# Attention heads of a hybrid encoder layer: the two branches in opposite halves of the TensorE array, one activation table for exp and ln, modulation vectors as rows

## The chip, the cores and the metric

The kernel runs on one core of a Trainium2 chip. The metric is the device time of one execution in microseconds (us): 1634.52 us is the median of three runs of the kernel before (1634.29 to 1636.72).

## The reference: what is computed

One layer of an encoder over 512 tokens of width 1024, all in float32. A conditioning vector `c` gives six modulation vectors (`mod = c @ w_ada + b_ada`). The layer then has two parts:

```
h    = rms_norm(x) * (1 + sc_m) + sh_m
q,k,v of two branches = h @ w_in                 # 8 heads of width 64 in each branch
stick-breaking:  z = q k^T / 8 (keys before the query only), sp = softplus(z)
                 between = sum of sp over the keys between key and query
                 o_sb = exp(log_sigmoid(z) - between) @ v
chunk attention: z = q k^T / 8 + rel_bias,  o_ca = softmax(z) @ v
mixed = (sigmoid(gate_sb) * (o_sb @ w_sb) + sigmoid(gate_ca) * (o_ca @ w_ca)) @ w_out
x    = x + gt_m * rms_norm(mixed)
x    = x + gt_f * rms_norm(top-4-of-32 mixture of experts(x))
```

## The kernel before, in words

Each engine runs one instruction list written out by hand; semaphores tie the lists together. The program has four stages: six projections (`job(0)` to `job(5)`, TensorE), the attention heads, the merge (gates, branch products and the output projection, eight more jobs), and the experts. Weights of the first three come in 1 MB chunks through SyncE's queue into four `raw` slots. ScalarE rounds each chunk to `w_hi` (`split_hi`, L807), VectorE subtracts to get `w_lo` (`split_lo`, L1096; `stream_one`, L1132, does the next chunk in line), and TensorE multiplies in three passes (`three`, L1612).

Before the heads TensorE reduces the partial sums of four modulation vectors over the partitions: 32 products of a 128x128 block of `mod_acc` with a column of ones, one result column each (L1692). ScalarE copies the columns, TensorE turns them (L1766), ScalarE stores them to memory as rows.

One round of the loop over heads (L1747) is on TensorE:

1. stick scores (L1754), each of four blocks followed by a triangular mask (L1756); `zs_ok`
2. the outputs of the head before: `attend_ca` (L1708), then `attend_sb` (L1719), 64 output rows each, in opposite halves of the array's columns
3. chunk scores (L1769), from the same 64 partitions as the stick scores; `zc_ok`
4. `gate_beside`: 24 full matmuls of an unrelated gate projection (L1614 to L1616), which give the other engines time
5. the running sum of softplus: 20 matmuls with `neg_tri` and `neg_ones` (L1780), after `sp_hi` and `sp_lo`; `stick_ok`
6. ten transposes of the softmax (L1790); `p_turned`

ScalarE in a round: Abs, Exp, Ln in two halves (L889 to L892), copies of the outputs of the head before (`take_outputs`, L869), `sp_hi` (L906), Exp of the softmax (L910), and after the sums the stick weights (L916, `a_ok`) and the copy `pT` (L918, `pT_ok`). Ln and Exp stand in different activation tables here, so each round loads two. VectorE: `sp` in halves (L1215), bias and maximum (L1223), `sp_lo` (L1230), division (L1235), the gate's bias (L1239). GpSimd loads the bias tile `rel` of the next head and issues four 1 MB copies that fill the experts' result rows (L663).

The scores of a head overwrite the PSUM banks that the stick weights of the head before are read from: `a_ok` of head h-1 releases the scores of head h. In heads 4 to 7 the gate uses job 7; the first half of its product (k = 0 to 3) needs the chunk that VectorE splits in head 2, the second half (k = 4 to 7) the chunk that VectorE splits in head 4.

Of the kernel before, what the change touches and what calls it, by code (L numbers as in the profile page):

```python
# [13 lines left out]
P = 128  # L14
# [119 lines left out]
def trunk_layer(nc, x, c, w_ada, b_ada, g_pre_mix, g_post_mix, w_in, rel_tiles, w_branch_sb, w_branch_ca,  # L134
                w_gate, b_gate, w_out, g_pre_ffn, g_post_ffn, w_router, b_router, w_e1, b_e1, w_e2, b_e2, out):
    ctx = ExitStack()
    with ctx:
# [31 lines left out]
        mod_row = keep("mod_row", [4 * KT, P])  # L169
# [219 lines left out]
        mod_turned = sem("mod_turned")  # L389
# [227 lines left out]
        def _(pool):  # L617
# [12 lines left out]
            step(pool.memset(ones[:, :], 1.0))  # L630
            step(pool.memset(tri_f[:, :], 0.0))
# [46 lines left out]
            pool.wait_ge(mod_stored, 16)  # L678
# [119 lines left out]
        def _(act):  # L798
# [20 lines left out]

            act.wait_ge(mod_zero, 1)  # L820
# [45 lines left out]
            act.wait_ge(mod_out, 2)  # L866
# [10 lines left out]

            for h in range(HEADS):
# [8 lines left out]
                if h >= 1:  # L887
                    act.wait_ge(sp_ok, 2 * h)
# [4 lines left out]
                if h >= 1:  # L893
                    take_outputs(h - 1)
                else:

                    act.wait_ge(mod_turned, 1)
                    act.copy(mod_row[:, :], ps[0:4 * KT, 6, 0:P]).then_inc(mod_taken, 1)
                    act.wait_ge(mod_taken, 2)
                    act.dma_start(mod_d[0:1, CW:3 * CW].rearrange("o (n p) -> (o n) p", p=P),  # L900
                                  mod_row[:, :]).then_inc(mod_stored, 16)
# [23 lines left out]
            act.copy(o_ca_hi[:, :, :], q_ca[:, :, :]).then_inc(o_hi_ok, 1)  # L925
            act.wait_ge(pre_taken, HEADS)
# [19 lines left out]
            act.copy(hT_hi[:, 0:4, :], mix[:, 0:4, :]).then_inc(mix_hi_ok, 1)  # L946
            split_job(N_PROJ + N_MERGE)
# [41 lines left out]
            act.sem_inc(xTe_ok, 1)  # L989
            act.wait_ge(top_ok, 1)  # L990
            act.activation(r_w[:, :, :], logit[:, :, :], ACT.Exp).then_inc(top_exp, 1)


# [68 lines left out]
            act.activation(small[:, 95:96], eps[:, 0:1], ACT.Sqrt)  # L1062
# [24 lines left out]
        def _(dve):  # L1087
# [119 lines left out]
            dve.wait_ge(bg_in, 16)  # L1207
            for h in range(HEADS):
                if h in (2, 4, 5):
                    stream_one()  # L1210
                if h >= 1:
                    dve.wait_ge(stick_ok, h)
                for n, half in enumerate(HALVES):
                    dve.wait_ge(soft_ok, 2 * h + n + 1)
                    dve.scalar_tensor_tensor(out=sp[:, half], in0=psf[:, half], scalar=0.0, in1=soft[:, half],  # L1215
# [815 lines left out]
```

## Time and profile before

| | |
|---|---|
| median of three runs | 1634.52 us |
| profiled execution | 1638.62 us, of which the span from first to last instruction is 1637.0 us |
| TensorE busy | 1508.7 us (92%) |
| VectorE, ScalarE, GpSimd busy | 400.4, 333.8, 186.4 us |
| mean granted TensorE clock | 0.964 |
| modulation and heads, L1692 to the first merge job | 177.30 to 360.88 us |

Times are microseconds from the first instruction. PE is TensorE, PEld its weight loads, DVE VectorE, ACT ScalarE, POOL GpSimd, SP SyncE. A float32 matmul stands as two records. "Idle before" is the engine's wait just ahead of an instruction, with what ended it. The clock is a share of 2.4 GHz: 1.00 is that level, 0.50 is 1.2 GHz, values between are means over a stretch with both.

### The profile page before, as it was taken

To read this page: it belongs to the slowest core of one execution; us is meant where nothing else is said; L and a number is where in the kernel's file an instruction comes from. 1 tells how busy PE (TensorE), PEld (TensorE's weight loads), DVE (VectorE), ACT (ScalarE), POOL (GpSimd) and SP (SyncE) were. 2 spreads that over 40 slices of the span, in tenths; PEclk is the share of its full clock that TensorE was granted. 3 is DMA by queue.
4 is the path that set the end of the run, shared out by engine and by line. 5 is a ranking of instruction groups with operands and counts; after the bars stand their busy time and mean duration, and the time that the engine had idled before them with its cause. 6 is when DMAs were issued, how large, how long until landed. Compare 5 with 4: busy or idle time off the path is not lost.

```text
span 1637.0 us, 33371 instructions
## 1 busy us (share of the span) xinstructions
PE 1508.7 (92%) x13704; PEld 792.5 (48%) x13704; DVE 400.4 (24%) x601; ACT 333.8 (20%) x425; POOL 186.4 (11%) x308
## 2 busy tenths in 40 slices
PE   2999999999998799999999898898998999999973
PEld 2788766668887234444433343243333343443431
DVE  6854143333456500100100100010001011010105
ACT  4322376763232100110100000000101010010111
POOL 2000011100021100110110111101101011010103
PEclk9999799999997899999999999999999999999987
DMA  9875177722276679999999999999999999999966
GB/s 346 318 271 189 44 244 244 244 91 96 96 306 258 244 277 390 395 395 405 396 407 407 406 400 404 406 406 397 407 407 414 405 406 415 407 418 404 384 231 257
DMA packets 122211, 533.50 MB, mean 326 GB/s; under 512 B 18769, under 2 KB 29961, under 8 KB 85873
## 3 DMA queue, kind: packets, MB, share of 16 engines
q1 hardware_dynamic: 94640, 459.32, 71.1%
q0 software_dynamic: 14528, 62.06, 11.1%
q10 hardware_dynamic: 12978, 11.17, 2.0%
q8 instruction: 50, 0.82, 0.2%
q14 instruction: 15, 0.12, 0.0%
HBM read 516.35 MB, written 44.45 MB: 343 GB/s over the span
## 4 chain that ended last, share of the span: by engine, by line
PE 77%; DMA 15%; SPq 2%; DVE 2%; issue 1%; ACT 1%; ACTq 0%; POOL 0%; DVEq 0%; POOLq 0%
PE ps L1911 29%; PE ps L1937 15%; DMA ring_b<-in_w_e 13%; PE ps L1614 7%; PE ps L1616 6%; PE ps L1615 6%; SPq L548 2%; PE ps L1754 2%; PE ps L1951 1%; PE ps L1780 1%; PE ps L1894 1%; PE ps L1708 1%; PE ps L1769 1%; DMA raw<-in_w_ada 1%; PE ps L1959 1%
## 5 line engine op out<-in xcount | busy, mean ns | idle before, releaser
L1911 PE MATMUL ps<-raw,xT_e 128*32 128x512 f32 x2720 | 305.6, 599 | 24.3 <-DMA raw<-in_w_e 24.3
L1937 PE MATMUL ps<-ring_d,hidT 128*32 128x256 f32 x5440 | 304.0, 382 | 2.2 <-DMA ring_d<-in_w_e 2.0
L1551 DVE TENSOR_SCALAR gate_c<-ps 128x512 f32<-128x512 f32 (+2 forms) x32 | 27.7, 866 | 901.7 <-PE ps L1911 900.1
L1937 PEld LDWEIGHTS ps<-ring_d,hidT 128*32 128x32 f32 x5440 | 173.4, 110 | 125.9 <-issue 11.1
L1911 PEld LDWEIGHTS ps<-raw,xT_e 128*32 128x32 f32 x2720 | 83.2, 110 | 229.6 <-issue 184.8
L1911 PE MATMUL ps<-ring_b,xT_e 128*32 128x512 f32 x1408 | 159.0, 593 | 9.1 <-DMA ring_b<-in_w_e 9.1
L1911 PE MATMUL ps<-ring_c,xT_e 128*32 128x512 f32 x1312 | 148.3, 593 | 7.9 <-DMA ring_c<-in_w_e 7.9
L997 ACT COPY xT_e<-ps 128x512 f32<-128x512 f32 (+2 forms) x32 | 23.2, 725 | 608.9 <-PE ps L1951 608.9
L1614 PE MATMUL ps<-hT_hi,w_hi 128*128 128x512 f32 x256 | 103.1, 403 | 4.9 <-DVE hT_lo L1196 4.9
L731 POOL DMA_DIRECT2D brow<-bias_parts x64 | 34.9, 545 | 620.3 <-PE ps L1923 619.2
L1616 PE MATMUL ps<-hT_hi,w_lo 128*128 128x512 f32 x256 | 102.1, 399 | 0.0
L1615 PE MATMUL ps<-hT_lo,w_hi 128*128 128x512 f32 x256 | 101.8, 398 | 0.0
L1911 PEld LDWEIGHTS ps<-ring_b,xT_e 128*32 128x32 f32 x1408 | 43.6, 110 | 118.6 <-issue 89.5
L1911 PEld LDWEIGHTS ps<-ring_c,xT_e 128*32 128x32 f32 x1312 | 40.8, 110 | 110.1 <-issue 83.0
L1101 DVE TENSOR_TENSOR w_lo<-raw,w_hi 128x2048 fp32r<-128x2048 f32 x28 | 64.0, 2291 | 102.8 <-ACT w_hi L812 99.1
L1018 ACT COPY y_out<-ps 128x512 f32<-128x512 f32 (+2 forms) x32 | 23.2, 725 | 285.9 <-PE ps L1937 285.9
L725 POOL DMA_DIRECT2D brow<-bias_parts x66 | 41.2, 624 | 249.9 <-PE ps L1894 204.9
L812 ACT CAST w_hi<-raw 128x2048 fp32r<-128x2048 f32 x28 | 53.2, 1910 | 75.7 <-PE ps L1616 59.1
L1614 PEld LDWEIGHTS ps<-hT_hi,w_hi 128*128 128x128 f32 x256 | 49.1, 192 | 16.5 <-issue 5.3
L1111 DVE SCALAR_TENSOR_TENSOR mod_acc<-raw,c_col,mod_acc 128x2048 f32<-128x2048 f32 x23 | 54.0, 2350 | 11.9 <-DMA raw<-in_w_ada 10.7
L1615 PEld LDWEIGHTS ps<-hT_lo,w_hi 128*128 128x128 f32 x256 | 49.2, 192 | 10.9
L1616 PEld LDWEIGHTS ps<-hT_hi,w_lo 128*128 128x128 f32 x256 | 49.2, 192 | 10.8
(347 smaller groups left out, 1507.4 us busy)
## 6 DMA issues: line engine op xcount, KB each, us to landing
raw<-in_w_e SPq DMA_DIRECT2D x128, 1024.0 KB, 19.2
ring_d<-in_w_e SPq DMA_DIRECT2D x128, 1024.0 KB, 22.7
ring_b<-in_w_e SPq DMA_DIRECT2D x66, 1024.0 KB, 26.0
ring_c<-in_w_e SPq DMA_DIRECT2D x62, 1024.0 KB, 23.6
raw<-in_w_ada SPq DMA_DIRECT2D x24, 1024.0 KB, 8.3
raw<-in_w_in SPq DMA_DIRECT2D x12, 1024.0 KB, 6.6
raw<-in_w_gate SPq DMA_DIRECT2D x8, 1024.0 KB, 5.2
expert_rows<-y_out ACTq DMA_DIRECT2D x52, 96.0 KB, 8.1
```

Of the source, the lines that this page charges most:

```text
L548: sp_.dma_start(dst, src).then_inc(ring_full[slot], 16)
L725: pool.dma_start(brow1[4 * part:4 * part + 4, :].bitcast(F32).rearrange("g (t n) -> g t n", t=2), bias1_d[part, bass.ds(e, 1), :].rearrang ...
L731: pool.dma_start(brow2[4 * part:4 * part + 4, :].bitcast(F32), bias2_d[part, bass.ds(e, 1), :].rearrange("o (g n) -> (o g) n", g=4)).then_ ...
L812: act.copy(w_hi[:, spl_slot, :], raw[:, raw_slot, :]).then_inc(hi_ready, 1)
L1101: dve.tensor_tensor(w_lo[:, spl_slot, :], raw[:, raw_slot, :], w_hi[:, spl_slot, :].bitcast(F32), ALU.subtract).then_inc(chunk_read, 1)
L1111: dve.scalar_tensor_tensor(out=mod_acc[:, q, :], in0=raw[:, n % NRAW, :], scalar=c_col[:, k:k + 1], in1=mod_acc[:, q, :], op0=ALU.mult, op ...
L1614: mm(out_, a_hi, b_hi, start=start, stop=False, skip_group_check=True)
L1615: mm(out_, a_hi, b_lo, start=False, stop=False, skip_group_check=True)
L1616: return mm(out_, a_lo, b_hi, start=False, stop=stop, skip_group_check=True)
L1754: mm(psf[:, a:a + n], k_sb[r, p, i * P:(i + 1) * P], q_sb[r, p, i * P:S], start=i < 3, stop=False, skip_group_check=True)
L1911: ins = mm(ps[LANE * g:LANE * g + LANE, u, :], xT_e[:, c_, LANE * u:LANE * u + LANE], w[:, :, g * 256:(g + 1) * 256], start=False, stop=la ...
L1937: ins = mm(ps[LANE * g:LANE * g + LANE, 4 + u // 2, u % 2 * 256:u % 2 * 256 + 256], h_k[:, 2 * u + k % 2, LANE * (k // 2):LANE * (k // 2) ...
```

## The change

- **Scores.** The stick scores of head h and the chunk scores of head h^1 (the neighbour in the pair) are issued in turn, from opposite 64-partition halves; the four masks follow in one piece. The banks of both are written at the round's start, so `a_ok` and `pT_ok` of the head before are both waited for there.
- **Outputs.** `attend` issues both branches' output matmuls in turn, in opposite column halves.
- **Gate.** 18 of the 24 matmuls of `gate_beside` stay ahead of the running sums, six come after the transposes. The bias addition moves to the start of VectorE's next round.
- **ScalarE.** One table set that has Abs, Exp and Ln is loaded ahead of the heads; no loads in the rounds. The outputs of the head before are taken after the softmax's Exp. `pT` is copied by VectorE.
- **VectorE.** Bias and maximum come ahead of `sp`; `sp_lo` is done in halves; `stream_one` of heads 2, 4 and 5 moves from the round's start to behind the division; then comes the copy `pT`. `sp`, `sp_lo` and `soft` share one buffer, `pT` gets its own.
- **Modulation.** Eight matmuls with a 32-column selector as the stationary operand give rows of 512; ScalarE copies and stores them in two transfers, and one later transfer of 4096 single values brings them back as columns.

The other table sets (square root, sigmoid, exp) are loaded by hand where they were loaded automatically.

```diff
+        sp_lo = at("sp_lo", [P, SC], F32R, Da.pos)
+        sp = at("sp", [P, SC], F32, Da.pos)
         soft = Da("soft", [P, SC])
-        sp_lo = at("sp_lo", [P, SC], F32R, Da.pos)
-        sp = Da("sp", [P, SC])
         sp_hi = Da("sp_hi", [P, SC], F32R)
+        mod_row = at("mod_row", [P, S], F32, Da.pos)
         stick = Da("stick", [P, SC])
-        pT = at("pT", [P, SC], F32, Da.pos)
+        pT = Da("pT", [P, SC])
         zb = Da("zb", [P, SC])
         rel = Da("rel", [P, S])
         gates_sb = at("gates_sb", [P, KT, S], F32, limit - KT * S * 4)
...
                     pool.wait_ge(rel_used, h)
-                pool.dma_start(rel[:, :], rel_tiles[h]).then_inc(rel_in, 16)
+                pool.dma_start(rel[:, :], rel_tiles[h ^ 1]).then_inc(rel_in, 16)
                 pool.wait_ge(rel_in, 16 * (h + 1))
...
-            act.copy(mod_col[:, :], ps[:, 3, 0:4 * KT]).then_inc(mod_taken, 1)
+            act.wait_ge(mod_out, 1 + LANES)
+            act.copy(mod_row[:, :], ps[:, 3, :]).then_inc(mod_taken, 1)
+            act.wait_ge(mod_taken, 1)
+            for r in range(2):
+                act.dma_start(mod_d[0, CW:3 * CW].rearrange("(g n) -> g n", n=2 * S)[:, r * S:(r + 1) * S],
+                              mod_row[r:r + 3 * LANE + 1:LANE, :]).then_inc(mod_stored, 16)
             def take_outputs(h):
                 r, p = DH * (h % 2), h // 2
+                c = DH - r
                 act.wait_ge(oc_ok, h + 1)
-                act.copy(q_ca[r:r + DH, p, :], ps[DH - r:2 * DH - r, 6, :]).then_inc(oc_taken, 1)
+                act.copy(q_ca[c:c + DH, p, :], ps[c:c + DH, 6, :]).then_inc(oc_taken, 1)
...
+            act.preload_act_table_set("natural_log_exp_and_others")
...
                     split_job(N_PROJ + 2, (0,))
                 act.wait_ge(zs_ok, h + 1)
                 if h >= 1:
-                    act.wait_ge(sp_ok, 2 * h)
+                    act.wait_ge(stick_ok, h)
                 step(act.activation(soft[:, :], psf[:, 0:SC], ACT.Abs))
                 step(act.activation(soft[:, :], soft[:, :], ACT.Exp, scale=-1.0))
                 for half in HALVES:
                     act.activation(soft[:, half], soft[:, half], ACT.Ln, bias=1.0).then_inc(soft_ok, 1)
...
                 if h >= 1:
                     act.wait_ge(stick_ok, h)
                 for n, half in enumerate(HALVES):
...
                     ins = act.activation(zq, zq, ACT.Exp, bias=small[:, 84 + i:85 + i],
                                          accum_out=small[:, 88 + i:89 + i])
                 ins.then_inc(exp_ok, 1)
+                if h >= 1:
+                    take_outputs(h - 1)
+                else:
+                    act.wait_ge(mod_stored, 32)
+                    act.dma_start(mod_col[:, :], mod_d[0, CW:3 * CW].rearrange("(k p) -> p k", p=P),
+                                  allow_slow_non_contiguous=True).then_inc(mod_col_in, 16)
                 act.wait_ge(stick_ok, h + 1)
-                if h >= 1:
-                    act.wait_ge(os_ok, h)
                 act.activation(stick[:, :], psf[:, 0:SC], ACT.Exp).then_inc(a_ok, 1)
-                act.wait_ge(p_turned, h + 1)
-                act.copy(pT[:, :], psf[:, 3 * 512:3 * 512 + SC]).then_inc(pT_ok, 1)
...
             dve.wait_ge(bg_in, 16)
+            def take_gate(h):
+                dve.wait_ge(pre_ok, h + 1)
+                dve.tensor_scalar(gates_sb[:, h, :], ps[:, 7, :], bg_col[:, h:h + 1], None,
+                                  ALU.add).then_inc(pre_taken, 1)
+
             for h in range(HEADS):
-                if h in (2, 4, 5):
-                    stream_one()
                 if h >= 1:
-                    dve.wait_ge(stick_ok, h)
...
+                    take_gate(h - 1)
                 dve.wait_ge(zc_ok, h + 1)
                 dve.wait_ge(rel_masked, h + 1)
-                if h >= 1:
-                    dve.wait_ge(oc_ok, h)
                 for i in range(NT):
...
                 ins.then_inc(rel_used, 1)
                 dve.wait_ge(rel_used, h + 1)
                 dve.tensor_scalar(small[:, 84:88], small[:, 80:84], -1.0, None, ALU.mult).then_inc(zb_ok, 1)
-                dve.wait_ge(sp_hi_ok, 2 * h + 2)
-                dve.tensor_tensor(sp_lo[:, :], sp[:, :], sp_hi[:, :].bitcast(F32), ALU.subtract).then_inc(sp_lo_ok, 1)
+                if h >= 1:
+                    dve.wait_ge(stick_ok, h)
+                for n, half in enumerate(HALVES):
+                    dve.wait_ge(soft_ok, 2 * h + n + 1)
+                    dve.scalar_tensor_tensor(out=sp[:, half], in0=psf[:, half], scalar=0.0, in1=soft[:, half],
+                                             op0=ALU.max, op1=ALU.add).then_inc(sp_ok, 1)
+                for n, half in enumerate(HALVES):
+                    dve.wait_ge(sp_hi_ok, 2 * h + n + 1)
+                    dve.tensor_tensor(sp_lo[:, half], sp[:, half], sp_hi[:, half].bitcast(F32), ALU.subtract
+                                      ).then_inc(sp_lo_ok, 1)
                 dve.wait_ge(exp_ok, h + 1)
                 step(dve.reciprocal(small[:, 92:96], small[:, 88:92]))
                 for i in range(NT):
                     zq = zb[:, QOFF[i]:QOFF[i] + QWID[i]]
                     ins = dve.tensor_scalar(zq, zq, small[:, 92 + i:93 + i], None, ALU.mult)
                 ins.then_inc(p_ok, 1)
-
...
+                if h in (2, 4, 5):
+                    stream_one()
+                if h >= 1:
+                    dve.wait_ge(oc_ok, h)
+                dve.wait_ge(p_turned, h + 1)
+                dve.tensor_copy(pT[:, :], psf[:, 3 * 512:3 * 512 + SC]).then_inc(pT_ok, 1)
+            take_gate(HEADS - 1)
             stream_one()
...
             pe.wait_ge(chunk_read, N_ADA_END)
-            for n in range(4 * KT):
...
+            for r in range(2):
+                for g in range(LANES):
+                    n = (2 * g + r) * S
+                    ins = mm(ps[LANE * g:LANE * g + LANE, 3, :], one_col[:, r, :],
+                             mod_acc[:, 1 + n // CW, n % CW:n % CW + S], start=r == 0, stop=r == 1,
+                             skip_group_check=True)
+                    if r == 1:
+                        ins.then_inc(mod_out, 1)
             pe.wait_ge(const_r, 2)
-            def attend_ca(h):
...
+            def scores(h):
+
+                r = slice(DH * (h % 2), DH * (h % 2) + DH)
+                c, p = slice(DH - r.start, 2 * DH - r.start), h // 2
+
+                def stick_scores(i):
+                    a, n = SOFF[i], SWID[i]
+                    return mm(psf[:, a:a + n], k_sb[r, p, i * P:(i + 1) * P], q_sb[r, p, i * P:S],
+                              start=i < 3, stop=False, skip_group_check=True)
+
+                def soft_scores(i):
+                    a, n = 1536 + QOFF[i], QWID[i]
+                    return mm(psf[:, a:a + n], q_ca[c, p, i * P:(i + 1) * P], k_ca[c, p, 0:n],
+                              start=i > 0, stop=True, skip_group_check=True)
+
+                if h >= 1:
+                    pe.wait_ge(a_ok, h)
+                    pe.wait_ge(pT_ok, h)
+                else:
+                    pe.wait_ge(proj_taken, N_PROJ)
+                    pe.wait_ge(mod_taken, 1)
+                for i in range(NT):
+                    stick_scores(i)
+                    ins = soft_scores(NT - 1 - i)
+                ins.then_inc(zc_ok, 1)
+                for i in range(NT):
+                    ins = mm(psf[:, SOFF[i]:SOFF[i] + P], ident_b[:, :], mask_b[:, :], start=False, stop=False,
+                             skip_group_check=True)
+                ins.then_inc(zs_ok, 1)
+
+            def attend(h):
+
+                r, c, hc = DH * (h % 2), DH - DH * (h % 2), h ^ 1
                 pe.wait_ge(pT_ok, h + 1)
...
                 pe.wait_ge(a_ok, h + 1)
                 if h >= 1:
+                    pe.wait_ge(os_taken, h)
                     pe.wait_ge(oc_taken, h)
                 for i in range(NT):
-                    ins = mm(ps[r:r + DH, 6, i * P:S], v_sb[:, i, h * DH:(h + 1) * DH],
...
+                    soft_ = mm(ps[c:c + DH, 6, i * P:S], v_ca[:, i, hc * DH:(hc + 1) * DH],
+                               pT[:, SOFF[i]:SOFF[i] + SWID[i]], start=i == 0, stop=i == NT - 1,
+                               skip_group_check=True)
+                    stick_ = mm(ps[r:r + DH, 6, i * P:S], v_sb[:, i, h * DH:(h + 1) * DH],
+                                stick[:, SOFF[i]:SOFF[i] + SWID[i]], start=i == 0, stop=i == NT - 1,
+                                skip_group_check=True)
+                soft_.then_inc(oc_ok, 1)
+                stick_.then_inc(os_ok, 1)
+
+            def gate_beside(h, k0, k1):
                 j, b = N_PROJ + h // 4, h % 4
                 if h >= 1:
                     pe.wait_ge(pre_taken, h)
                 cols = slice(b * P, (b + 1) * P)
-                for c_ in range(2):
+                for k in range(k0, k1):
+                    c_, k4 = k // 4, k % 4
                     m = job_chunks(j) + c_
-                    pe.wait_ge(hi_ready, m + 1)
-                    pe.wait_ge(chunk_read, raw_chunks(j)[c_][0] + 1)
+                    if k4 == 0:
+                        pe.wait_ge(hi_ready, m + 1)
+                        pe.wait_ge(chunk_read, raw_chunks(j)[c_][0] + 1)
                     wh = w_hi[:, m % NSPL, :].rearrange("p (k n) -> p k n", k=4)
                     wl = w_lo[:, m % NSPL, :].rearrange("p (k n) -> p k n", k=4)
-                    for k4 in range(4):
...
+                    ins = three(ps[:, 7, :], wh[:, k4, cols], wl[:, k4, cols], hT_hi[:, k, :], hT_lo[:, k, :],
+                                k == 0, k == KT - 1)
+                if k1 == KT:
+                    ins.then_inc(pre_ok, 1)
+                    if b == 3:
+                        pe.wait_ge(pre_ok, h + 1)
+                        pe.sem_inc(chunk_used, 2)
...
             for h in range(HEADS):
-                r, p = slice(DH * (h % 2), DH * (h % 2) + DH), h // 2
+                scores(h)
                 if h >= 1:
...
-                gate_beside(h)
+                    attend(h - 1)
+                gate_beside(h, 0, 6)
                 pe.wait_ge(sp_hi_ok, 2 * h + 2)
-                pe.wait_ge(sp_lo_ok, h + 1)
+                pe.wait_ge(sp_lo_ok, 2 * h + 2)
...
                         ins = pe.transpose(psf[:, o:o + P], zb[:, q:q + P], ident[:, :])
                 ins.then_inc(p_turned, 1)
-            attend_ca(HEADS - 1)
-            attend_sb(HEADS - 1)
+                gate_beside(h, 6, KT)
+            attend(HEADS - 1)
```

TensorE, between the scores of head 1 and what follows, before (`q_sb,k_sb` are stick scores, `k_ca,q_ca` chunk scores, `pT` and `stick` the outputs of head 0):

```order
L1754 MATMUL ps<-q_sb,k_sb 128x128
L1756 MATMUL ps<-mask_b,ident_b 128x128
L1708 MATMUL ps<-pT,v_ca 64x512 [waits mod_taken,pT_ok]
L1708 MATMUL ps<-pT,v_ca 64x384
L1708 MATMUL ps<-pT,v_ca 64x256
L1708 MATMUL ps<-pT,v_ca 64x128
L1719 MATMUL ps<-stick,v_sb 64x512 [waits a_ok]
L1719 MATMUL ps<-stick,v_sb 64x384
L1719 MATMUL ps<-stick,v_sb 64x256
L1719 MATMUL ps<-stick,v_sb 64x128
L1769 MATMUL ps<-k_ca,q_ca 128x512
L1769 MATMUL ps<-k_ca,q_ca 128x384
```

The same place now, from the end of the scores on:

```order
L1728 MATMUL ps<-q_sb,k_sb 128x128
L1733 MATMUL ps<-k_ca,q_ca 128x128
L1747 MATMUL ps<-mask_b,ident_b 128x128 x4
L1760 MATMUL ps<-pT,v_ca 64x512 [waits a_ok,pT_ok]
L1763 MATMUL ps<-stick,v_sb 64x512
L1760 MATMUL ps<-pT,v_ca 64x384
L1763 MATMUL ps<-stick,v_sb 64x384
L1760 MATMUL ps<-pT,v_ca 64x256
L1763 MATMUL ps<-stick,v_sb 64x256
L1760 MATMUL ps<-pT,v_ca 64x128
L1763 MATMUL ps<-stick,v_sb 64x128
```

The chunk scores moved from behind the outputs into the scores, and both pairs alternate.

VectorE, where the round of head 3 ends and that of head 4 begins, before (`w_lo` is the chunk that the second half of the gate of heads 4 to 7 needs):

```order
L1239 TENSOR_SCALAR gates_sb<-ps,bg_col 128x512 [waits pre_ok]
L1101 TENSOR_TENSOR w_lo<-raw,w_hi 128x2048 [waits chunk_used,hi_ready]
L1215 SCALAR_TENSOR_TENSOR sp<-ps,soft 128x640 [waits soft_ok,stick_ok]
L1215 SCALAR_TENSOR_TENSOR sp<-ps,soft 128x640 [waits soft_ok]
L1223 ISA zb,small<-ps,rel 128x128 [waits oc_ok,rel_masked,zc_ok]
```

VectorE in the round of head 4 now, from `sp_lo` on:

```order
L1243 TENSOR_TENSOR sp_lo<-sp,sp_hi 128x640 [waits sp_hi_ok] x2
L1246 RECIPROCAL small<-small 128x4 [waits exp_ok]
L1249 TENSOR_SCALAR zb<-zb,small 128x128 [waits dve_step]
L1249 TENSOR_SCALAR zb<-zb,small 128x256
L1249 TENSOR_SCALAR zb<-zb,small 128x384
L1249 TENSOR_SCALAR zb<-zb,small 128x512
L1110 TENSOR_TENSOR w_lo<-raw,w_hi 128x2048 [waits chunk_used,hi_ready]
L1256 COPY pT<-ps 128x1280 [waits p_turned,oc_ok]
```

The split of that chunk moved from the round's first instruction to behind the division (`exp_ok` of the same head), ahead of the copy `pT`. On TensorE the matmul of k = 4 in head 4 still waits for it, ahead of the running sums.

## Rows read from the trace of the kernel before

**Rows 1.** The page: span, and the chain by engine.

```profile
span 1637.0 us, 33371 instructions
...
PE 77%; DMA 15%; SPq 2%; DVE 2%; issue 1%; ACT 1%; ACTq 0%; POOL 0%; DVEq 0%; POOLq 0%
```

**Rows 2.** Windows by head: length; PE, PEld, DVE, ACT, POOL; clock; DMA share; GB/s.

```profile
177.30:188.10 10.80, 10.80 (x65) 10.79 (x64) 0.00 (x0) 1.86 (x1) 0.00 (x0) 0.63 0.00 0
188.10:211.14 23.04, 22.83 (x75) 14.73 (x75) 6.87 (x18) 12.98 (x21) 2.66 (x6) 0.66 0.17 58
211.14:232.34 21.20, 20.98 (x91) 13.60 (x91) 6.99 (x18) 13.50 (x21) 2.79 (x6) 0.92 0.66 214
...
293.26:312.86 19.60, 19.38 (x90) 13.06 (x90) 9.22 (x19) 15.31 (x22) 2.69 (x6) 1.00 0.84 281
...
356.95:360.88 3.93, 3.93 (x17) 1.88 (x17) 0.00 (x0) 0.58 (x1) 0.00 (x0) 1.00 0.00 0
sum 183.58, PE 180.13 PEld 120.51 DVE 62.46 ACT 116.67 POOL 18.76; mean PE 18.01 PEld 12.05 DVE 6.25 ACT 11.67 POOL 1.88
```

**Rows 3.** Windows inside heads 0 and 1, same columns.

```profile
188.10:203.90 15.80, 15.80 (x32) 8.64 (x33) 3.43 (x12) 9.13 (x11) 0.00 (x0) 0.50 0.01 2
...
214.90:218.30 3.40, 3.40 (x10) 1.33 (x10) 0.00 (x0) 3.08 (x3) 0.00 (x0) 0.60 1.08 328
```

**Rows 4.** Chain of head 5: start us, us, what.

```profile
293.26 1.12 PE ps L1754 x2
...
296.91 1.86 PE ps L1708 x5
...
300.77 2.35 PE ps L1769 x8
...
308.83 2.72 PE ps L1780 x20
311.57 1.25 ACT stick L916
```

**Rows 5.** Timeline of ACT in head 5: start us, us, engine, line, operation.

```profile
296.95 1.24 ACT L889 ACTIVATE soft<-ps 128x1280 f32<-128x1280 f32 x1 [0.83 <-PE ps L1756]
...
299.51 1.28 ACT L892 ACT_TABLE_LOAD   x1
300.80 1.36 ACT L892 ACTIVATE soft<-soft 128x640 f32<-128x640 f32 x2
...
303.28 1.36 ACT L906 CAST sp_hi<-sp 128x640 fp32r<-128x640 f32 x2
...
305.95 0.40 ACT L910 ACTIVATE zb<-zb,small 128x128 f32<-128x128 f32 x1
```

**Rows 6.** Timeline of DVE in head 5.

```profile
296.15 2.29 DVE L1101 TENSOR_TENSOR w_lo<-raw,w_hi 128x2048 fp32r<-128x2048 f32 x1 [5.21 <-ACT w_hi L812]
301.64 1.56 DVE L1215 SCALAR_TENSOR_TENSOR sp<-ps,soft 128x640 f32<-128x640 f32 x2 [3.19 <-ACT soft L892]
...
305.00 1.48 DVE L1230 TENSOR_TENSOR sp_lo<-sp,sp_hi 128x1280 fp32r<-128x1280 f32 x1
...
308.49 1.27 DVE L1235 TENSOR_SCALAR zb<-zb,small 128x128 f32<-128x128 f32 x4
309.68 0.75 DVE L1239 TENSOR_SCALAR gates_sb<-ps,bg_col 128x512 f32<-128x512 f32 x1
```

**Rows 7.** Experts: one chunk in the timeline of PE, and weight loads by line.

```profile
544.69 2.78 PE L1911 MATMUL ps<-ring_c,xT_e 128*32 128x512 f32 x24
...
L1911 PEld LDWEIGHTS ps<-ring_c,xT_e 128*32 128x32 f32 x1312 | 40.8, 110 | 110.1 <-issue 83.0 <-DMA ring_c<-in_w_e 26.9
```

**Rows 8.** DMA issues: xcount, KB each, median us to landing.

```profile
rel<-in_rel_bias POOLq DMA_DIRECT2D x8, 256.0 KB, 3.1
...
expert_rows<-in_x POOLq DMA_DIRECT2D x27, 9.2
...
g_col<-in_g_pre_ffn POOLq DMA_DIRECT2D x1, 4.0 KB, 17.5
```

More of the change, by code:

```diff
@@ L168, in trunk_layer @@
         mod_col = keep("mod_col", [P, 4 * KT])
-        mod_row = keep("mod_row", [4 * KT, P])
+        one_col = keep("one_col", [P, 2, LANE])
         c_col = keep("c_col", [P, KT])
@@ L388, in trunk_layer @@
         mod_out = sem("mod_out")
[L389 removed]
+        mod_col_in = sem("mod_col_in")
         mod_taken = sem("mod_taken")
@@ L1059, in _ @@
             rows_out(nb - 1, LOW, LOW * nb + low_row - LOW, EC * nb)
-            act.activation(small[:, 95:96], eps[:, 0:1], ACT.Sqrt)
+            act.preload_act_table_set("sqrt_and_others")
             def first_choice(t):
@@ L1207, in _ @@
             dve.wait_ge(bg_in, 16)
+            def take_gate(h):
+                dve.wait_ge(pre_ok, h + 1)
+                dve.tensor_scalar(gates_sb[:, h, :], ps[:, 7, :], bg_col[:, h:h + 1], None,
+                                  ALU.add).then_inc(pre_taken, 1)
             for h in range(HEADS):
-                if h in (2, 4, 5):
-                    stream_one()
                 if h >= 1:
-                    dve.wait_ge(stick_ok, h)
-                for n, half in enumerate(HALVES):
-                    dve.wait_ge(soft_ok, 2 * h + n + 1)
-                    dve.scalar_tensor_tensor(out=sp[:, half], in0=psf[:, half], scalar=0.0, in1=soft[:, half],
-                                             op0=ALU.max, op1=ALU.add).then_inc(sp_ok, 1)
+                    take_gate(h - 1)
                 dve.wait_ge(zc_ok, h + 1)
                 dve.wait_ge(rel_masked, h + 1)
-                if h >= 1:
-                    dve.wait_ge(oc_ok, h)
                 for i in range(NT):
@@ L1236, in _ @@
                 ins.then_inc(p_ok, 1)
-                dve.wait_ge(pre_ok, h + 1)
-                dve.tensor_scalar(gates_sb[:, h, :], ps[:, 7, :], bg_col[:, h:h + 1], None,
-                                  ALU.add).then_inc(pre_taken, 1)
+                if h in (2, 4, 5):
[5 more added lines that the diff above has]
+            take_gate(HEADS - 1)
             stream_one()
@@ L1690, in _ @@
             pe.wait_ge(chunk_read, N_ADA_END)
-            for n in range(4 * KT):
-                ins = mm(ps[:, 3, n:n + 1], mod_acc[:, 1 + n // (2 * KT), (n % (2 * KT)) * P:(n % (2 * KT) + 1) * P],
-                         ones[:, 0:1], start=True, stop=True, skip_group_check=True)
-            ins.then_inc(mod_out, 1)
-            pe.wait_ge(const_r, 2)
-            def attend_ca(h):
-                r = DH - DH * (h % 2)
-                pe.wait_ge(pT_ok, h + 1)
-                if h == 0:
-                    pe.wait_ge(mod_taken, 2)
-                else:
-                    pe.wait_ge(os_taken, h)
-                for i in range(NT):
-                    ins = mm(ps[r:r + DH, 6, i * P:S], v_ca[:, i, h * DH:(h + 1) * DH],
-                             pT[:, SOFF[i]:SOFF[i] + SWID[i]], start=i == 0, stop=i == NT - 1,
-                             skip_group_check=True)
-                ins.then_inc(oc_ok, 1)
@@ L1715, in attend_sb @@
+            def attend(h):
+                r, c, hc = DH * (h % 2), DH - DH * (h % 2), h ^ 1
+                pe.wait_ge(pT_ok, h + 1)
                 pe.wait_ge(a_ok, h + 1)
                 if h >= 1:
+                    pe.wait_ge(os_taken, h)
                     pe.wait_ge(oc_taken, h)
                 for i in range(NT):
-                    ins = mm(ps[r:r + DH, 6, i * P:S], v_sb[:, i, h * DH:(h + 1) * DH],
-                             stick[:, SOFF[i]:SOFF[i] + SWID[i]], start=i == 0, stop=i == NT - 1,
-                             skip_group_check=True)
@@ L1747, in _ @@
+                if k1 == KT:
[3 more added lines that the diff above has]
+                        pe.sem_inc(chunk_used, 2)
             for h in range(HEADS):
-                r, p = slice(DH * (h % 2), DH * (h % 2) + DH), h // 2
+                scores(h)
                 if h >= 1:
-                    pe.wait_ge(a_ok, h)
-                for i in range(NT):
-                    a, n = SOFF[i], SWID[i]
-                    mm(psf[:, a:a + n], k_sb[r, p, i * P:(i + 1) * P], q_sb[r, p, i * P:S],
-                       start=i < 3, stop=False, skip_group_check=True)
-                    ins = mm(psf[:, a:a + P], ident_b[:, :], mask_b[:, :], start=False, stop=False,
-                             skip_group_check=True)
@@ L1758, in _ @@
-                ins.then_inc(zs_ok, 1)
-                if h >= 1:
-                    attend_ca(h - 1)
-                    attend_sb(h - 1)
-                else:
-                    pe.wait_ge(proj_taken, N_PROJ)
-                    pe.wait_ge(mod_taken, 1)
-                    pe.transpose(ps[0:4 * KT, 6, 0:P], mod_col[:, :], ident[:, :]).then_inc(mod_turned, 1)
-                for i in (3, 2, 1, 0):
-                    a, n = 1536 + QOFF[i], QWID[i]
-                    ins = mm(psf[:, a:a + n], q_ca[r, p, i * P:(i + 1) * P], k_ca[r, p, 0:n],
-                             start=i > 0, stop=True, skip_group_check=True)
```

31 lines of the change are left out of this document (10 added, 21 removed).

## The prediction

> **What bounds the kernel now.** I read the page first: 77% of the chain that ended last is TensorE [rows 1]. Next come the windows by head, to see whether that holds where the change is: in head 5 TensorE is busy for 19.38 of 19.60 us at clock 1.00 [rows 2]. Head 0 takes 23.04 us at a mean clock of 0.66, and its first 15.8 us run at 0.50, the 1.2 GHz level, behind 10.8 us of one-column matmuls [rows 2, 3]. Head 1 takes 21.20 us; 3.4 us of it have a clock of 0.60 [rows 2, 3]. Of heads 1 to 7 four look like head 1, three like head 5. Then the chain of head 5: stick scores, outputs, chunk scores, gate, running sums, all on TensorE, and only then 1.25 us of ScalarE (the stick weights) until the next scores [rows 4]. ScalarE's table loads are visible in its timeline [rows 5], but TensorE has other work meanwhile. So a round is the sum of TensorE's work, and a change gains there by shortening TensorE until the line Abs, Exp, Ln, sp, sums on the other engines becomes the longer one. From the modulation to the end of the last outputs it is 183.58 us in all [rows 2]. The merge takes its operands from the heads and its weights through slots that TensorE frees, so I let all that follows move along whole.
>
> **Modulation.** 10.80 us go [rows 2]. Eight matmuls in 32-column groups come, 16 records of 512 columns. An expert chunk has 24 such records in 2.78 us [rows 7], so 1.9; without overlap 16 x 0.56 = 9.0 (a record of 512 stick columns [rows 4]). I take 2.1. Head 0's scores now wait for ScalarE's copy of 512 columns: 1280 take 1.24 [rows 5], so 0.5 to 1.24, taken 0.75. Together 2.9. The one table load, 1.28 us [rows 5], lies beside head 0's scores. The transfer back as columns moves 4096 single values; 4 KB of such took 17.5 us [rows 8], so 17.5 to 70 us as an estimate, while the router, its reader, comes behind all heads and the merge: nothing. GpSimd's three small memsets lie at the program's start beside the first weight transfers: nothing, at most 1 us if uncovered.
>
> **A round, from the start of the scores.** The chunk scores alone take 2.35 us [rows 4]; both branches side by side take 2.35 at best, 4.7 one after the other. No row of before has two row halves at once; the nearest, the experts' column groups, overlap nearly fully [rows 7], so 2.45. Today the stick scores start at 293.26 and Abs at 296.95 [rows 4, 5], 3.69 us, hence 1.34 for four masks that each stand alone between scores. In one piece they cost between 0.34 (one of them) and 1.34; I take 0.6. Abs then starts at 3.05.
>
> From Abs to Ln it is 2.56 us without the load [rows 5]. The first `sp` starts 0.84 after Ln, and both halves take 1.56 [rows 5, 6]: 4.96 after Abs. The second `sp_hi` adds 0.7 (half of 1.36 [rows 5]), the second `sp_lo` 0.8 (half of 1.48 [rows 6] and its start): 6.6 after Abs with handovers, so the sums may start at 9.65.
>
> TensorE meanwhile: 3.05, then the paired outputs, between 2.35 (one branch's columns) and 3.93 as now [rows 2], taken 2.45; then 18 gate matmuls. Today's 24 fill the time from 303.12 to 308.83 [rows 4], 5.71, so 4.3. That ends at 9.8, so both lines meet. Sums 2.72 [rows 4]: 12.5. The softmax's Exp starts after `sp_hi` at 8.75 and needs 3.81 until the division ends (305.95 to 309.76 [rows 5, 6]): 12.55. Transposes: the sums of head 5 end at 311.55, the next scores start at 312.86, 0.22 of it idle [rows 2, 4], so 1.1; I take 1.2, to 13.8. The `pT` copy of 1280 columns on VectorE is between 1.48 (`sp_lo`, the same columns) and 1.9 (0.75 for 512 from PSUM, scaled) [rows 6]; I take 1.55, to 15.4. The stick weights (12.5 to 13.8) and the last six gate matmuls (to 15.2) end before. Eight handovers of about 0.06 add 0.5: a round of 15.9 us, 8 x 15.9 = 127.2. If the gate no longer covered ScalarE's line, each us missing would count eightfold.
>
> **Heads 2 and 5.** VectorE's chunk split, 2.29 us [rows 6], now runs from 12.6 to 14.9, ahead of the `pT` copy, which ends at 16.5 in place of 15.4: 1.1 each, 2.2.
>
> **Head 4.** The split moved behind the division, but TensorE needs it at k = 4 of the gate, ahead of the sums. TensorE stands from 3.05 + 2.45 + 2.9 = 8.4 to 14.9, 6.5 us. Then six matmuls 1.4, sums 2.72, transposes 1.2, copy 1.55, handovers 0.5: 22.3. After such a pause I expect a stretch at 1.2 GHz, as in head 0 [rows 3]: 1.7 more, 24.0, which is 8.1 over a plain round. Nothing hides it.
>
> **Clock.** A head with a slow stretch costs 21.20 - 19.60 = 1.6 us [rows 2]. None to all eight could have one: 0 to 12.8. Denser scores speak for fewer than today's four, new short waits against; I take two, 3.2.
>
> **Sum.** 2.9 + 127.2 + 2.2 + 8.1 + 3.2 + 2.45 (last outputs) = 146.05, so 183.58 - 146.05 = 37.5 less. The profiled execution took 1638.62, which gives 1601.1; it lies 4.1 above the median of the runs, 1634.52, which gives 1597.0. Transfers: the bias tile is issued about 5 us into the round before and needed 2.5 us into its own, 13 us later; 3.1 us plus the fill copies' 9.2 ahead of it [rows 8] just fit.
>
> **Rivals.**
> - *Row halves take turns.* No row shows them overlapping. The scores take 4.7: 2.25 x 8 = 18.0 more, 1615.
> - *Column halves take turns.* Outputs stay at 3.93: the gate ends at 11.3, the sums at 14.0, the copy at 16.75, 1.3 later in six heads (head 0 has none, head 4 waits anyway), and 1.5 at the end: 9.5 more, 1606.5. Against it: 24 records in 2.78 us, with weight loads of 110 ns each, 2.64 in all, that lie beside the matmuls [rows 7].
> - *Both take turns.* 27.5 more: 1624.5.
> - *Smoother.* No slow stretch, head 4 back at full clock, handovers free: 3.2 + 1.7 + 4.0 less, 1588.
> - *Half clock holds, slower.* TensorE's new waits keep it at 1.2 GHz for long, as at head 0's start [rows 3]. A round has 15.1 us of TensorE work at 2.4 GHz; at head 0's mean of 0.66 that is 22.9, with 0.8 of waits 23.7, and 8 x 23.7 + 2.2 + 6.4 + 2.9 + 3.7 = 204.8: 21 more than now, 1656. It decides the sign from a mean round of 21.2, over a third of TensorE's work at the low level. Against it: gate and sums are full matmuls, and all heads but the first keep a mean of 0.92 or more today [rows 2].
>
> In the Trainium skill, page "TensorE: Matmul & The Clock Gate", section "The mechanism", a weight load passes a matmul in flight only if it goes to another row group. By that rule the output pairs, both on all 128 partitions, would load between matmuls, and the rival with column halves in turn, 1606.5, would be the likelier. The experts' groups also use all 128 partitions and hide their loads [rows 7]; the trace disagrees with the rule here, so that rival keeps its small chance.
>
> **How the numbers follow.** Forecast 0.55, smoother 0.14, column halves in turn 0.10, row halves in turn 0.10, both 0.04, half clock 0.05, something that leaves the time as it is 0.02. The forecast's own range is 1591 to 1603. With the smoother case and the two single rivals 1586 to 1616 holds nearly nine in ten. Faster by over 0.2%, about what this measurement tells from no change: 0.93; within 0.2%: 0.02; slower: 0.05.
>
> **What would show it.** Right: the modulation at about 2 us and the heads' start near 180; stick and chunk scores starting in pairs, Abs 3 us after them; rounds near 16 us with TensorE nearly filled; in head 4 a TensorE wait of about 6.5 us for `w_lo` and a round over 21 us. Wrong: scores of 4.7 us, outputs near 4, a clock under 0.8 in most rounds, a wait for the bias tile, or a merge that starts earlier without the end coming earlier.

## The result and the profile after

The changed kernel takes 1621.16 us (median of four runs, 1618.60 to 1621.56), the kernel before 1634.40 (four runs, 1631.53 to 1636.72): ratio 0.9917, 95% interval 0.9898 to 0.9935. It is faster by 13 us, where 37.5 were forecast, and its time lies 5 us above the upper end of the range.

First the windows by head of the kernel after, the answer to [rows 2] (length; busy PE, PEld, DVE, ACT, POOL; clock; DMA share; GB/s): modulation with its copy, eight rounds, last outputs.

```profile
177.87:180.60 2.73, 1.86 (x17) 0.38 (x17) 0.00 (x0) 2.45 (x2) 0.00 (x0) 1.00 0.00 0
180.60:197.25 16.65, 13.85 (x75) 11.29 (x75) 8.11 (x20) 10.04 (x16) 2.61 (x6) 0.90 0.62 206
197.25:212.65 15.40, 14.85 (x91) 11.03 (x91) 8.62 (x21) 11.46 (x18) 2.59 (x6) 1.00 0.77 223
212.65:228.64 15.99, 14.85 (x91) 11.04 (x91) 10.73 (x22) 9.96 (x18) 2.82 (x6) 1.00 0.82 280
...
244.04:267.12 23.08, 16.18 (x90) 12.03 (x91) 10.82 (x22) 13.07 (x19) 2.62 (x6) 0.85 0.98 335
...
313.97:316.35 2.38, 2.38 (x17) 1.31 (x17) 0.46 (x1) 0.00 (x1) 0.00 (x0) 1.00 0.00 0
sum 138.48, PE 123.41 PEld 91.22 DVE 75.43 ACT 86.76 POOL 18.15; mean PE 12.34 PEld 9.12 DVE 7.54 ACT 8.68 POOL 1.82
```

The stage that the change touches went from 183.58 us [rows 2] to 138.48: 45.1 us less, more than forecast. The first merge job starts at 316.35 in place of 360.88, 44.5 earlier. So the loss lies behind it, and it shows where one follows one instruction of the expert loop through both traces. VectorE's `gate_c` ends the first product of every block; these are two of the last blocks of 64 tokens in the timeline of VectorE, before:

```profile
1400.11 0.69 DVE L1551 TENSOR_SCALAR gate_c<-ps 128x512 f32<-128x512 f32 x1 [19.18 <-PE ps L1911]
1469.11 0.69 DVE L1551 TENSOR_SCALAR gate_c<-ps 128x512 f32<-128x512 f32 x1 [19.18 <-PE ps L1911]
```

and after:

```profile
1368.96 0.69 DVE L1569 TENSOR_SCALAR gate_c<-ps 128x512 f32<-128x512 f32 x1 [30.91 <-PE ps L1936]
1450.66 0.69 DVE L1569 TENSOR_SCALAR gate_c<-ps 128x512 f32<-128x512 f32 x1 [31.78 <-PE ps L1936]
```

Ahead of these two, every block comes 42.9 to 44.4 us earlier after the change, the last of them 42.9 (1376.06 before, 1333.18 after). Then VectorE waits 30.91 and 31.78 us for TensorE where it waited 19.18 twice: 11.7 + 12.6 = 24.3 us given back in two steps. All blocks behind are 18.4 us earlier, the end of the span 17.4 [rows 1].

What TensorE does in the first step is in its timeline, after:

```profile
1341.33 1.09 PE L1984 MATMUL ps<-ident,hid 128*128 128x128 f32 x8
1347.15 1.19 PE L1919 MATMUL ps<-brow,sel 8*128 8x512 f32 x2 [4.73 <-issue]
1348.27 1.92 PE L1936 MATMUL ps<-raw,xT_e 128*32 128x512 f32 x4
1352.63 1.08 PE L1936 MATMUL ps<-raw,xT_e 128*32 128x512 f32 x4 [2.43 <-issue]
```

and the same place before:

```profile
1384.21 1.09 PE L1959 MATMUL ps<-ident,hid 128*128 128x128 f32 x8
1385.23 0.73 PE L1894 MATMUL ps<-brow,sel 8*128 8x512 f32 x2
1385.89 7.07 PE L1911 MATMUL ps<-raw,xT_e 128*32 128x512 f32 x64
```

Between the transposes and the bias product TensorE stands 4.73 us, and once more 2.43 us after four matmuls; no engine and no transfer is named ("issue"). The two stops are 7.2 of the 11.7 us. The rest is slow work right behind them, at a clock of 0.58 and 0.57, mostly the 1.2 GHz level, in the windows of the kernel after:

```profile
1346.00:1352.00 6.00, 3.04 (x6) 0.68 (x7) 0.00 (x0) 0.00 (x0) 1.26 (x2) 0.58 1.02 407
1352.00:1358.00 6.00, 5.37 (x32) 1.71 (x35) 0.00 (x0) 0.00 (x0) 0.00 (x0) 0.57 0.93 344
```

The windows around the second stop, after, speak against missing weights:

```profile
1422.00:1428.00 6.00, 1.25 (x14) 0.86 (x8) 0.00 (x0) 1.60 (x2) 0.00 (x0) 0.79 1.00 390
1428.00:1434.00 6.00, 3.04 (x6) 0.69 (x7) 0.00 (x0) 0.00 (x0) 1.27 (x2) 0.50 0.65 254
1434.00:1440.00 6.00, 5.90 (x33) 1.72 (x36) 0.00 (x0) 0.00 (x0) 0.00 (x0) 0.58 0.16 30
```

The transfers still run at 390 GB/s as TensorE stops and run dry behind its stop (0.16, 30 GB/s): each load waits for a slot that TensorE has to free. The place is the jump back of this loop in TensorE's program:

```
with pe.Fori(b_pair + 2, b_low, 2) as b:
    step_of(b, BIG, LOW)        # w1_run of a LOW block comes first
    step_of(b + 1, LOW, BIG)    # ends in the transposes of the BIG block
```

It runs three times here, so it jumps back twice, and there are two stops. One line of the page's section on DMA queues (packets, MB, share) differs accordingly, before:

```profile
q8 instruction: 50, 0.82, 0.2%
```

and after:

```profile
q8 instruction: 67, 1.10, 0.3%
```

These are packets of 16 KB that carry instructions: 17 more. From 1330 to 1460 us of the changed kernel, 130 us with both jumps in them, there are 15 of them; in the same 130 us before (1370 to 1500) there is one.

### The profile page after: what moved, and what is told of

Same layout as the page of the kernel before. It is cut to its first block, busy times and chain, and to the rows that moved or that the text cites. A ratio compares the mean times of both kernels' runs of the same rounds, so it can differ in the third digit from the quotient of the medians.

```text
span 1619.6 us, 33274 instructions
## 1 busy us (share of the span) xinstructions
PE 1463.5 (90%) x13655; PEld 768.0 (47%) x13655; DVE 413.2 (26%) x617; ACT 303.1 (19%) x398; POOL 187.2 (12%) x311
## 4 chain that ended last, share of the span: by engine, by line
PE 69%; DMA 17%; DVE 5%; SPq 4%; ACT 3%; issue 3%; ACTq 0%; POOL 0%; DVEq 0%; POOLq 0%
PE ps L1936 27%; DMA ring_b<-in_w_e 15%; PE ps L1962 15%; PE ps L1632 6%; PE ps L1634 6%; PE ps L1633 6%; SPq L549 3%; PE ps L1976 1%; PE ps L1919 1%; PE ps L1805 1%; PE ps L1728 1%; DMA raw<-in_w_ada 1%; PE ps L1984 1%; PE ps L1948 1%; PE ps L1853 1%
## 5 line engine op out<-in xcount | busy, mean ns | idle before, releaser
L1936 PE MATMUL ps<-raw,xT_e 128*32 128x512 f32 x2720 | 313.1, 606 | 29.2 <-DMA raw<-in_w_e 24.0
```

Of the source, the lines that this page charges most:

```text
L1936: ins = mm(ps[LANE * g:LANE * g + LANE, u, :], xT_e[:, c_, LANE * u:LANE * u + LANE], w[:, :, g * 256:(g + 1) * 256], start=False, stop=la ...
```

## Experiments

Theory A, code loading: TensorE's program arrives in pieces of 16 KB, and a limited number of them stays at hand. Whether the pair loop fits depends on where its start lies against the pieces. The change took 91 TensorE instructions out of the program ahead of it and so moved the loop. Theory B: the weight stream sets the end, and an earlier start brings nothing. Theory C: a wait for another engine that the profile does not name. The loop has 1628 instructions, or 6.4 pieces of 256; both counts are from the built programs.

**The changed kernel, 64 instructions further on.**

```diff
-            pe.wait_ge(consts, 4)
+            for _ in range(129):
+                pe.wait_ge(consts, 4)
```

This stands at the start of TensorE's program; two such waits become one instruction.

> The changed kernel with 64 more TensorE instructions (waits on a semaphore that has long arrived) at the start of TensorE's program, where TensorE stands until 26 us; nothing else differs. Theory A, code loading: the loop over pairs of a LOW and a BIG block is longer than what TensorE holds of its program in the position that the change gave it, so each jump back stops TensorE for 12 us; 64 instructions further on it begins behind a boundary of 16 KB and takes one piece less. Then both LOW blocks behind a jump take 19.2 us from the other block's end to their own gate_c, not 30.9 and 31.8, fewer 16 KB instruction packets are seen between 1300 and 1500 us (8 in place of 21), and the time is 1621 - 24 = 1597. Theory B, the weight stream sets the end: the gaps stay, 1621. Theory C, a wait on another engine that the profile doesn't name (a bias row from GpSimd, say): the gaps stay, 1621.

Measured: 1594.28 us, ratio to before 0.9733 (0.9707 to 0.9760); 50 instruction packets. The two gaps, VectorE's waits ahead of `gate_c`:

```profile
1358.64 0.69 DVE L1569 TENSOR_SCALAR gate_c<-ps 128x512 f32<-128x512 f32 x1 [19.17 <-PE ps L1937]
1427.63 0.69 DVE L1569 TENSOR_SCALAR gate_c<-ps 128x512 f32<-128x512 f32 x1 [19.17 <-PE ps L1937]
```

With nothing but waits added, ahead of any work, both stops are gone and the kernel is 27 us faster by the medians, 30 by the two ratios. B and C fall.

**256 instructions** (513 waits in the loop above).

> As the first, but with 256 more instructions, a whole piece of 16 KB at 64 bytes each: the loop's place against the boundaries is that of the changed kernel again, while everything behind begins as much later in the program. Theory A: the two gaps of 12 us come back, 1621. If it were the delay or the mere number of instructions ahead of the loop, it would go like the kernel with 64, 1597. Theories B and C: 1621.

Measured: 1624.41, ratio 0.9926 (0.9903 to 0.9949); 68 packets; gaps of 31.15 and 29.75 us. The stops return with a whole piece, so it is the position within a piece that decides, neither the delay nor the number of instructions.

**The kernel before, 128 instructions further on.**

> The kernel before with 128 more instructions at the same place. Its TensorE program has 91 instructions more ahead of the loop than the changed one, so 128 more bring the loop's start to within some 40 instructions of where the changed kernel has it. Theory A: the kernel before now gets the two stops of 12 us at the jumps back, 1634 + 24 = 1658. Theories B and C: 1634.

Measured: 1652.21, ratio 1.0095 (1.0067 to 1.0124); 68 packets. The stops are in the kernel before too, without any of the change:

```profile
1402.91 0.69 DVE L1551 TENSOR_SCALAR gate_c<-ps 128x512 f32<-128x512 f32 x1 [27.31 <-PE ps L1912]
1480.18 0.69 DVE L1551 TENSOR_SCALAR gate_c<-ps 128x512 f32<-128x512 f32 x1 [27.46 <-PE ps L1912]
```

Each costs 8.2 us here, not the 12 expected: TensorE stands once (4.77 us in the first), not twice. By the count it has 54 instructions of the loop's first piece to run behind the jump, in place of 17, which fits but was not tested by itself.

**Where the boundary lies: 160, 192, 24 and 208 instructions.** Each was run once, and the gaps decide.

> The changed kernel with 160 more instructions at the start of TensorE's program. By the place at which TensorE stood a second time in the changed kernel (behind 17 instructions of the loop), the loop starts 239 instructions into a piece of 256 there; it has 1628 instructions. With 160 more it starts at 143 and ends at 1771, within seven pieces (1792). Code loading with these counts: no stops at the two jumps, both gaps 19.2 us, about 1594. If only the count of added instructions or the delay decides, there is no reason for it to go as with 64 and not as with 256.

> As the one with 160, but 192: the loop then starts at 175 and ends at 1803, in the eighth piece. Code loading with these counts: the stops are back, gaps of 27 to 31 us behind both jumps, 16 or more instruction packets between 1300 and 1500 us, about 1610 to 1622. Without it, or with a loop that is counted wrongly: as with 160.

> The changed kernel with 24 more instructions at the start of TensorE's program. The kernel with 192 more had no stops although the count put its loop's end 11 instructions into an eighth piece. Either the boundary lies later than I read it (17 instructions behind the loop's start in the changed kernel; it would have to be 28 to 54): then with 24 more the loop still starts ahead of it, and the stops are there, gaps near 31 us, 67 or 68 instruction packets in all, about 1620. Or the boundary was read rightly and the loop is shorter, or a few instructions in the eighth piece cost nothing: then the loop starts 7 instructions behind the boundary, no stops, 50 packets, about 1594.

> As the one with 24, but 208, between the 192 that had no stops and the place of the kernel before with 128 more, 219 by the same count, that had them. It only narrows where the stops begin: with them (67 or 68 packets, 1610 to 1622) the boundary lies 28 to 43 instructions behind the loop's start in the changed kernel, without them (50 packets, 1593) 44 to 54, if the loop's 1628 instructions count.

Measured: with 160, 1591.60 us, 50 packets, no stops; with 192, 1593.26, 50 packets, no stops; with 24, 1592.57, 49 packets, no stops; with 208, 1610.23, 68 packets, gaps of 27.71 and 26.75 us. The expectation for 192 missed. The run with 24 leaves the boundary where it was read and says that either the loop's end was counted some instructions too late or a few instructions of an eighth piece cost nothing; which of the two stays open. By the count, 11 instructions in the eighth piece are free and 27 are not. In all, the changed kernel's loop has no stops with 24, 64, 160 and 192 instructions added, and has them with 0, 208 and 256. Where they occur, some nine packets come in each pass; by the count the loop lies in eight pieces there, and in seven where there are no stops (with 192, 11 instructions into an eighth).

**Head 4's split early.** On top of the 64 instructions:

```diff
                 dve.tensor_scalar(small[:, 84:88], ...).then_inc(zb_ok, 1)
+                if h == 4:
+                    stream_one()
...
-                if h in (2, 4, 5):
+                if h in (2, 5):
                     stream_one()
```

> The changed kernel with the 64 instructions, and head 4's split of a weight chunk moved on VectorE from behind the division to behind the negated row maxima (2.29 us, where VectorE stands 1.8 us). Theory A and the stall of 6.6 us in head 4 as a loss on the path to the end: head 4's round falls from 23.1 to about 16 us, and the time is 7 less than the kernel with 64 alone, 1590. Theory B, the weight stream sets the end: no gain from an earlier start, 1621 (or as the kernel with 64 alone).

Measured: 1583.89, ratio 0.9667 (0.9637 to 0.9697). That is 10 us less than with the 64 instructions alone, where 7 were expected. Head 4's round is 15.72 us; it had 23.08 in the changed kernel and 24.60 (243.92 to 268.52) in the profile with the 64 instructions. TensorE keeps a wait of 0.50 for `sp_lo`, which the split now delays. The earlier start reaches the end, so the experts do not absorb it.

**All three splits early.**

> As the kernel with 64 instructions and head 4's early split (1583.9), with the splits of heads 2 and 5 moved to the same place too. If the 0.6 us that the rounds of heads 2 and 5 are longer than the plain ones is the split ahead of the pT copy: rounds of 15.4 in place of 16.0, 1.2 less in all, 1582.7. If the split then delays sp by 0.5 us, as it does in head 4 (15.7 against 15.4): 0.6 less in all.

Measured: 1586.89, ratio 0.9701 (0.9666 to 0.9736), not to be told from the kernel above. The rounds of heads 2, 4 and 5 are 15.7 us: the second expectation, 0.3 us gained in each of heads 2 and 5.

**Branch by branch.** The 64 instructions, and in `scores`:

```diff
                 for i in range(NT):
                     stick_scores(i)
+                for i in range(NT):
                     ins = soft_scores(NT - 1 - i)
```

The loop of `attend` is cut in the same way.

> The changed kernel with the 64 instructions ahead (1594.3 alone), and in scores and attend the matmuls of one branch all stand ahead of those of the other, where the change lets them alternate; halves, operands and counts are the same. If two halves of the array work at once only on neighbours in the queue: scores 4.7 us in place of 2.35, outputs 4.6 in place of 2.3, the two branches' records no longer in pairs; TensorE then sets the round (4.7 + 0.4 + 4.6 + 4.1 for the gate before the sums, 13.8 in place of 9.6): about 4.2 more in eight rounds (head 0 and 4 less), 20 to 34 us, 1614 to 1628. If the pairing of the matmuls brings nothing by itself, or the array finds the free half anyhow: 1594.

Measured: 1613.38, ratio 0.9874 (0.9825 to 0.9922): 19 us more than with the pairs by the medians, 23 by the two ratios. A plain round takes 18.08 us. From the first score to the masks it is 3.93 us (214.90 to 218.83), outputs 3.86; in the changed kernel 2.36 and 2.30. So the neighbourhood in the queue is worth 1.6 us each, not the 2.3 expected. The timeline of TensorE shows why:

```profile
214.90 1.95 PE L1729 MATMUL ps<-q_sb,k_sb 64*128 64x512 f32 x5 [0.35 <-DVE pT L1256]
216.48 0.69 PE L1734 MATMUL ps<-k_ca,q_ca 64*128 64x512 f32 x1
216.69 0.48 PE L1729 MATMUL ps<-q_sb,k_sb 64*128 64x256 f32 x2
217.01 0.59 PE L1734 MATMUL ps<-k_ca,q_ca 64*128 64x512 f32 x1
217.02 0.27 PE L1729 MATMUL ps<-q_sb,k_sb 64*128 64x128 f32 x1
```

L1734 stands behind every L1729 in the program, but its first record starts ahead of L1729's last ones: where the two branches meet, they still overlap.

**Two table loads in each head again.** The 64 instructions, and:

```diff
+                act.preload_act_table_set("natural_log")
                 for half in HALVES:
                     act.activation(soft[:, half], ..., ACT.Ln, bias=1.0)
...
+                act.preload_act_table_set("natural_log_exp_and_others")
                 act.wait_ge(zb_ok, h + 1)
```

> The changed kernel with the 64 instructions ahead (1594.3 alone), and in each head two table loads on ScalarE again, one ahead of the Ln and one ahead of the softmax's Exp (1.28 us each in the kernel before). As the prediction has it, the line of Abs, Exp, Ln, sp now ends where TensorE's own work does (in the changed kernel the sums wait 0.2 us for it), so the first load puts the sums 1.1 to 1.3 us later and the second the transposes by up to as much again: 8 x 1.2 = 10 to 8 x 2.3 = 18 us, 1604 to 1612. If the loads lie beside TensorE's work, as they did in the kernel before: 1594.

Measured: 1614.26, ratio 0.9879 (0.9832 to 0.9926): 20 us more by the medians, 24 by the ratios, above the 18 of the upper end. A plain round takes 18.03 us, 2.63 more, which is nearly both loads of 1.28 us in full. TensorE's waits in one round:

```profile
227.06 0.47 PE L1808 MATMUL ps<-sp_hi,neg_tri 128*128 128x512 f32 x1 [1.47 <-DVE sp_lo L1245]
231.18 1.31 PE L1818 MATMUL ps<-ident,zb 128*128 128x128 f32 x10 [1.17 <-DVE zb L1251]
```

**One table set in the kernel before.** The change's seven loads alone.

> The kernel before with the change's seven table loads alone (one set for Exp and Ln through all heads, 17 loads fewer); TensorE's program is unchanged, so the place of its loops too. If the loads lie beside TensorE's work there, as the prediction says of the kernel before: no change, 1634. If ScalarE's line counts in the kernel before as it does in the changed one (20 us for the same 16 loads): up to 20 less, 1614.

Measured: ratio 1.0008 (0.9984 to 1.0031), medians 1638.69 and 1634.09: no change. The heads' stage loses 1.4 us (178.63 to 360.80, 182.17 us), which the end does not show. The same 16 loads are worth nothing in the kernel before, where TensorE's own work is the longer line, and 20 us in the changed one, where both lines meet at the sums. The pairs are one part of what shortened TensorE's line; what the gate's six moved matmuls and VectorE's new order give by themselves was not run.

## Why the prediction missed, point by point

- **Modulation**, 2.9 with the copy: 2.73. Right.
- **Pairs.** The scores and masks, 3.05 until Abs: 2.80 (298.51 to 301.31). Outputs, 2.45: 2.30. Both rivals in which halves take turns fall. In the timeline of head 7 of the kernel after both output halves start together, and the next loads lie beside them:

```profile
301.20 0.64 PE L1760 MATMUL ps<-pT,v_ca 128*64 128x512 f32 x1
301.21 0.13 PEld L1763 LDWEIGHTS ps<-stick,v_sb 128*64 128x64 f32 x1
301.21 0.64 PE L1763 MATMUL ps<-stick,v_sb 128*64 128x512 f32 x1
301.25 0.14 PEld L1760 LDWEIGHTS ps<-pT,v_ca 128*64 128x64 f32 x1
301.26 0.14 PEld L1763 LDWEIGHTS ps<-stick,v_sb 128*64 128x64 f32 x1
```

- **The round**, 15.9: 15.40 in the plain heads. Over-sized by 0.5, which the eight handovers had been given; 8 x 0.5 = 4.0. That both lines meet at the sums was right: the gate ends 0.19 us ahead of `sp_lo` in head 7.
- **Heads 2 and 5**, 1.1 more each: 0.59. The `pT` copy then starts at 227.00, right behind the split (224.80, 2.29 us), and would otherwise have waited for the transposes anyway.
- **Head 4**, a wait of 6.5 for `w_lo` and 8.1 more: 6.56 and 7.68, as the timeline of TensorE has it:

```profile
258.62 0.77 PE L1632 MATMUL ps<-hT_hi,w_hi 128*128 128x512 f32 x1 [6.56 <-DVE w_lo L1110]
```

- **Clock**, 3.2 for two slow stretches besides head 4: one, in head 0 (0.90), 1.25. The bias tile took longer to land, 6.1 us in place of 3.1 [rows 8], and no round waited for it.
- **Sum**, 146.05: 138.48. The errors all have one sign, 7.6 us, most of it rounds and clock; the rival "smoother" had 8.9. That the heads gave 7.6 us more than the sum had made the miss smaller by as much, which is luck.
- **"I let all that follows move along whole."** This is the step that failed. 44.5 us arrive at the merge, 42.9 at the first expert block (1.3 of the difference is the gathering product L1885, 10.81 us after and 9.51 before, at a clock of 0.67 in place of 0.76), and 18.4 behind the last stop: TensorE stands for its own instructions at both jumps back of the pair loop, which costs 24.3 us with the slow work behind each stop. I had argued it from data: operands and slots. The position of the code is not among them. No rival had it, so the range could not hold it; the sign that the prediction named for its own failure, a merge that starts earlier without the end coming earlier, is seen in part: 44.5 us at the merge, 17.4 at the end.
- With the loop in a free position, one without stops, the change is worth 0.9733 of the time before, 1591 against 1634.5; the forecast was 0.977. The mechanism in the heads was right, and code loading hid more than half of it.

Could it have been read ahead? The profile's page of the kernel before has 50 instruction packets, and in 130 us of the pair loop there is one, so it could be seen that the loop was held. That 91 instructions leave the program ahead of it could be counted in the two programs. Whether the new position fits could not be read from the trace before; it was a rival worth 24 us that the prediction lacked.

The Trainium skill, page "Runtime: NRT & Kernel Launch", section "Instruction fetch mechanics", says that TensorE's instruction memory holds 128 KiB and is refilled in blocks of 16 KiB or 256 instructions, and that a taken branch whose target is not in the current window of two pages waits for its fetch. The runs agree with the block (packets of 16 KB; the same stops after a shift of 256), and with a hold of about that size: 6.4 blocks of loop run without a packet at one position and are loaded in every pass at another. With the window of two pages the runs here disagree for TensorE: in the kernel before it jumps back twice over more than six blocks without a stop, and between 1382 and 1528 us no instruction packet comes on that queue.

## What to carry over

Follow one repeated instruction through both traces before explaining a lost gain: the place where its lead shrinks is the place to look. A stop with "issue" right behind a loop's jump back, with more instruction packets on the profile's page, was code loading here; a few cheap instructions at an idle place ahead of the loop moved it, and such a shift belongs beside any change that alters the instruction count ahead of a long loop. And what lies beside a longer line costs nothing until that line is shortened: the table loads were worth nothing in the kernel before and 20 us in the changed one.

## What the runs showed of the hardware

- TensorE's loop of 1628 instructions costs nothing at its jump back in some positions and 7.6 to 12.6 us a jump in others, part of it as work at the 1.2 GHz level behind the stop.
- Two matmuls in opposite column halves, both on all 128 partitions, run at once, with the next weight loads beside them (2.30 us for both branches' outputs, 3.86 branch by branch). By the Trainium skill, page "TensorE: Matmul & The Clock Gate", section "The mechanism", a load overlaps matmuls in flight only for another row group (an earlier sentence there adds a load into the background weight buffer), and matmuls start in program order. The loads here lie beside matmuls on the same 128 rows, which disagrees with the first taken without that addition; L1734 starts ahead of later L1729 records, which disagrees with the second.
- The fastest kernel here by its median is the changed one with 64 more instructions and one split moved: 1583.89 us, 0.9667 of the time before.
